# A two-layer recurrent trunk: gate product in four column groups, growth of the triangular inverse in two quarters of the array

## The edit

The gate weights are packed into 32 columns (eight used), and the eight products over the model dimension go to four groups of 32 output rows, two products in each. ACT copies the four partial sums out, and a product with a selecting matrix adds them and puts the gates into rows 0 and 32 of another bank. The gate rows on DVE move from behind tile 3 to behind tile 4. In the growth both results of a step land in the rows that their operands come from, in one bank that alternates with the step, and one ACT instruction copies them out instead of two. First growth makes one turned copy only. In the tail of the mixer one state's turn moves behind the growth, the low halves of the mLSTM output move behind the recurrence, the memory products change their order, and a masked operand is built by one POOL instruction instead of two.

```diff
@@ -172,7 +173,8 @@
 
         zflat = z[:, :, :].rearrange("p a b -> p (a b)")
 
-        gatew = area(OPEN + 2 * P, KT, CH)
+        gatew = area(OPEN + 2 * P, KT, CH // 2)
+        gate_parts = area(0, T, of=zflat)
         wa2, g2s = (area(OPEN + 2 * P + (i + 1) * DA, DA) for i in range(2))
 
         og = area(0, HB, T)
...
@@ -215,12 +217,7 @@
         ati = area(2560, NCH, NJ, CH, of=spare)
         t1 = area(2560 + NCH * NJ * CH, NCH, NJ, CH, of=spare)
         xx = zflat.rearrange("p (c x j n) -> p c x j n", c=NCH, x=2, j=NJ)
-        def xi(q, c, j):
-            return xx[PART[q], c, q, j, :]
-
-        def xti(q, c, j):
-            return xx[PART[1 - q], c, q, j, :]
-
+        xi, xti = xx[:, :, 0, :, :], xx[:, :, 1, :, :]
         bkt = [area(at, NJ, 2, NA) for at in (26184, 26696, 19144, 19656, 27208)]
         yr = area(7944, NCH, NJ, NA)
         slot = lambda c: (c + 1) % NCH
...
@@ -445,8 +442,14 @@
             pe.wait_ge(gatew_in.sem, gatew_in.by(L, 64))
             pe.wait_ge(xf_ready.sem, xf_ready.by(L, KT))
             for k in range(KT):
-                last = pe.matmul(bank[4][0:CH, 0:T], gatew[:, k, :], x[:, k, :], start=(k == 0), stop=(k == KT - 1))
+                rows = slice(32 * (k % 4), 32 * (k % 4) + 32)
+                last = pe.matmul(bank[4][rows, 0:T], gatew[:, k, :], x[:, k, :], start=(k < 4), stop=(k >= 4))
             last.then_inc(gates_mm.sem, 1)
+
+        def gates_added(pe, L):
+
+            pe.wait_ge(gates_copied.sem, gates_copied.by(L, 1))
+            pe.matmul(bank[5][0:CH, 0:T], gatesel[:, :], gate_parts, start=True, stop=True).then_inc(gates_mm.sem, 1)
 
         def lora_pair(pe, L, pair):
...
@@ -668,31 +671,25 @@
 
         LEVELS = [(lv, c) for lv in range(6) for c in range(NCH) if lv < NLV[c]]
 
-        def growth_bank(n):
-            return 2 * ((n + 1) % 2) if n < NCH else 2
-
         def first_growth(pe, L, c):
 
             pe.wait_ge(t1_ready.sem, t1_ready.by(L, c + 1))
             if c >= 2:
                 pe.wait_ge(x_copied.sem, x_copied.by(L, c - 1))
             for j in range(NJ):
-                for q, part in enumerate(PART):
-                    pe.matmul(bank[growth_bank(c) + q][part, j * CH:(j + 1) * CH], t1[part, c, j, :], ident[part, part],
-                              start=True, stop=True)
-                for q, part in enumerate(PART):
-                    last = pe.matmul(bank[growth_bank(c) + q][PART[1 - q], j * CH:(j + 1) * CH], ident[part, part],
-                                     t1[part, c, j, :], start=True, stop=True)
+                for part in PART:
+                    last = pe.matmul(bank[2 + c % 2][part, j * CH:(j + 1) * CH], xti[part, c, j, :],
+                                     ident[part, part], start=True, stop=True)
             last.then_inc(x_mm.sem, 1)
 
         def product(pe, L, n):
 
             lv, c = LEVELS[n]
-            pe.wait_ge(x_copied.sem, x_copied.by(L, max(LEVELS.index((lv - 1, c)) + 1, NCH - 1)))
+            pe.wait_ge(x_copied.sem, x_copied.by(L, LEVELS.index((lv - 1, c)) + 1))
             pe.wait_ge(t1_ready.sem, t1_ready.by(L, n - 1))
             for j in range(NJ):
-                for q, part in enumerate(PART):
-                    last = pe.matmul(bank[n % 2][PART[1 - q], j * CH:(j + 1) * CH], ati[part, c, j, :], xi(q, c, j),
+                for part in PART:
+                    last = pe.matmul(bank[n % 2][part, j * CH:(j + 1) * CH], ati[part, c, j, :], xi[part, c, j, :],
                                      start=True, stop=True)
             last.then_inc(t1_mm.sem, 1)
...
@@ -700,15 +697,16 @@
 
             lv, c = LEVELS[n]
             pe.wait_ge(t1_ready.sem, t1_ready.by(L, n + 1))
-            pe.wait_ge(x_copied.sem, x_copied.by(L, n))
+            pe.wait_ge(x_copied.sem, x_copied.by(L, n - 1))
+            if lv < NLV[c] - 1:
+                for j in range(NJ):
+                    for part in PART:
+                        pe.matmul(bank[2 + n % 2][part, j * CH:(j + 1) * CH], xti[part, c, j, :], t1[part, c, j, :],
+                                  start=True, stop=True)
             for j in range(NJ):
-                if lv < NLV[c] - 1:
-                    for q in range(2):
-                        pe.matmul(bank[2 + q][PART[q], j * CH:(j + 1) * CH], xti(q, c, j), t1[PART[1 - q], c, j, :],
-                                  start=True, stop=True)
-                for q in range(2):
-                    last = pe.matmul(bank[2 + q][PART[1 - q], j * CH:(j + 1) * CH], t1[PART[1 - q], c, j, :],
-                                     xti(q, c, j), start=True, stop=True)
+                for part in PART:
+                    last = pe.matmul(bank[2 + n % 2][part, (NJ + j) * CH:(NJ + j + 1) * CH], t1[part, c, j, :],
+                                     xti[part, c, j, :], start=True, stop=True)
             last.then_inc(x_mm.sem, 1)
 
         def scores_of_chunk(pe, L, c):
...
@@ -820,11 +818,12 @@
                     pe.wait_ge(r_ready.sem, r_ready.by(L, c))
                     rhs = rsb[:, :, :]
                 for j in range(NJ):
-                    for q, part in enumerate(PART):
-                        last = pe.matmul(bank[1][part, j * NA:(j + 1) * NA], xti(q, c, j), rhs[PART[1 - q], j, :],
+                    for part in PART:
+                        last = pe.matmul(bank[1][part, j * NA:(j + 1) * NA], xti[part, c, j, :], rhs[part, j, :],
                                          start=True, stop=True)
                 last.then_inc(u_mm.sem, 1)
                 if c == 0:
+                    left_over(pe, L, NLEFT - 2)
                     left_over(pe, L, NLEFT - 1)
                 if c == 1:
                     samples_memory_products(pe, L, 2)
...
@@ -858,6 +857,7 @@
             last.then_inc(ss_mm.sem, 1)
             samples_memory_after(pe, L, 0)
             samples_memory_after(pe, L, 1)
+            samples_memory_after(pe, L, 2)
             pe.wait_ge(sw_ready.sem, sw_ready.by(L, 1))
             pe.wait_ge(y_ready.sem, y_ready.by(L, NPC))
             for half, chunks_ in enumerate(((NPC, 0, 1, 2), (3,))):
...
@@ -869,7 +869,6 @@
                                              ident[part, part], start=True, stop=True)
             last.then_inc(y_back.sem, 1)
 
-            samples_memory_after(pe, L, 2)
             samples_memory_after(pe, L, 3)
 
         def tensor_mixers(pe, L):
...
@@ -912,7 +911,7 @@
         NUM_AT = (7, 12)
         SCORES_AT = (9, 14)
         HEAD_AT = (17, 18, 19, 20)
-        LEFT_AT = (21, 21, 22, 22, 23, 23, 24, 24, 25, 25, 25, 26, NSTEP)
+        LEFT_AT = (21, 21, 22, 22, 23, 23, 24, 24, 25, 25, 26, NSTEP, NSTEP)
 
 
         def rwkv_tile_previous(act, L, t):
...
@@ -1090,11 +1089,9 @@
 
             lv, c = LEVELS[n]
             act.wait_ge(x_mm.sem, x_mm.by(L, n + 1))
-            for q in range(2):
-                rows = slice(0, P) if lv < NLV[c] - 1 else PART[1 - q]
-                last = act.activation(xx[rows, c, q, :, :].rearrange("p j s -> p (j s)"), 
-                                      bank[growth_bank(n) + q][rows, 0:NJ * CH], ACT.Copy)
-            last.then_inc(x_copied.sem, 1)
+            lo, hi = int(lv == NLV[c] - 1), 1 + int(lv > 0)
+            act.activation(xx[:, c, lo:hi, :, :].rearrange("p x j s -> p (x j s)"),
+                           bank[2 + n % 2][:, lo * NJ * CH:hi * NJ * CH], ACT.Copy).then_inc(x_copied.sem, 1)
 
         SPREAD = (0, 1, 2, NPC, 3)
...
@@ -1221,10 +1218,10 @@
         def gate_rows(dve, L):
             stt, ts = dve.scalar_tensor_tensor, dve.tensor_scalar
 
-            dve.wait_ge(gates_mm.sem, gates_mm.by(L, 1))
+            dve.wait_ge(gates_mm.sem, gates_mm.by(L, 2))
             dve.wait_ge(gatew_in.sem, gatew_in.by(L, 64))
-            ts(row[:, 0, :], bank[4][0:HB, 0:T], gbias[:, 0:1], None, ALU.add)
-            ts(row[:, 1, :], bank[4][32:32 + HB, 0:T], gbias[:, 1:2], None, ALU.add)
+            ts(row[:, 0, :], bank[5][0:HB, 0:T], gbias[:, 0:1], None, ALU.add)
+            ts(row[:, 1, :], bank[5][32:32 + HB, 0:T], gbias[:, 1:2], None, ALU.add)
             dve.drain()
             stt(out=row[:, 2, :], in0=row[:, 1, :], scalar=-1.0, in1=row[:, 1, :], op0=ALU.mult,
                 op1=ALU.max).then_inc(absf_ready.sem, 1)
...
@@ -1545,6 +1542,7 @@
                 dve.wait_ge(u_mm.sem, u_mm.by(L, c + 1))
                 dve.tensor_copy(uv[PART[0], c, :, 0, :], heads4(bank[1])[PART[0]]).then_inc(u_ready.sem, 1)
                 if c == 0:
+                    left_over_done(dve, L, NLEFT - 2)
                     left_over_done(dve, L, NLEFT - 1)
                 if c == 1:
                     head_sums(dve, L, 0)
...
@@ -1568,9 +1566,6 @@
                 if c == 2:
                     dve.wait_ge(samples_mm.sem, samples_mm.by(L, 2))
                     tt(rsb_s[:, :, :], heads4(bank[3]), yr[:, slot(NPC), :, :], ALU.add).then_inc(rs_ready.sem, 1)
-                    dve.wait_ge(yb_hi.sem, yb_hi.by(L, 1))
```

(71 more changed lines are left out.)

## The computation

```python
def _layer(x, st, w):
    x = _layer_norm(ALPHA * x + 0.5 * _swiglu(x, w['ffn1_wg'], w['ffn1_wu'], w['ffn1_wd']), ...)
    p = x @ w['w_in']
    ya, shift, wkv = _rwkv7(p[..., :RWKV_COLS], ...)
    yb, conv, C, n, m = _mlstm(p[..., RWKV_COLS:], ...)
    mix = jnp.concatenate([ya, yb], axis=-1) @ w['w_out']
    x = _layer_norm(ALPHA * x + mix, w['ln2_g'], w['ln2_b'])
    x = _layer_norm(ALPHA * x + 0.5 * _swiglu(x, w['ffn2_wg'], w['ffn2_wu'], w['ffn2_wd']), ...)

# _rwkv7: the recurrence over the tokens of a head
def step(S, inp):
    r_t, w_t, k_t, v_t, kk_t, a_t = inp
    sa = jnp.einsum('bhvk,bhk->bhv', S, -kk_t)
    S = (S * w_t[:, :, None, :] + sa[..., None] * (kk_t * a_t)[:, :, None, :]
         + v_t[..., None] * k_t[:, :, None, :])
    return S, jnp.einsum('bhvk,bhk->bhv', S, r_t)

# _mlstm: eight more columns of p are the input and forget gates of four heads
qk_pre, v, o_pre, i_pre, f_pre = jnp.split(p, MLSTM_SPLITS, axis=-1)
log_i = i_pre + i_bias
log_f = jax.nn.log_sigmoid(f_pre + f_bias)
```

## Where the time went without the edit

| | |
|---|---|
| median of three runs | 1619.48 us (1609.27 to 1620.91) |
| profiled execution, its own time | 1619.01 us |
| its span | 1617.3 us |
| PE busy | 1529.2 us (95%) |
| DVE busy | 837.1 us (52%) |
| ACT busy | 698.0 us (43%) |
| POOL busy | 375.7 us (23%) |
| chain that ended last | PE 87%, DVE 5%, ACT 5% |
| PE busy of the stretch 399 to 407 us (first growth) | 5.56 of 8 us, ACT 7.18 |
| PE busy of the stretch 407 to 458 us (growth) | 47.24 of 51 us |
| PE busy of the stretch 477 to 512 us (mostly recurrence) | 31.14 of 35 us |

### Its profile

One profiled execution on the slowest core, in us unless ns is written; L12 is line 12 of the kernel. 1 busy time (PEld: TensorE's weight loads), 2 busy tenths in 40 slices (PEclk: granted clock), 3 DMA queues, 4 the chain that ended last, 5 costly groups with the idle time before them and its releaser, 6 DMA issues.

```text
span 1617.3 us, 34931 instructions
## 1 busy us (share of the span) xinstructions
PE 1529.2 (95%) x13914; PEld 1465.1 (91%) x13914; DVE 837.1 (52%) x1313; ACT 698.0 (43%) x1215; POOL 375.7 (23%) x390
## 2 busy tenths in 40 slices
PE   7999998999899899999899999989989998999995
PEld 7999997998877899999799999979978787999994
DVE  4444345677366654444454444365944576444343
ACT  4333335666435453333353333367564255333332
POOL 6222460012231422222122222000131323222110
PEclk9999999999988999999999999999999699999998
DMA  7454552443113455544345544434430433555430
GB/s 207 144 155 143 160 154 78 119 118 81 29 50 108 133 154 145 154 144 149 117 130 151 147 143 157 143 88 110 104 82 3 115 105 112 165 145 153 145 116 32
DMA packets 307945, 197.75 MB, mean 122 GB/s; under 512 B 7616, under 2 KB 283104, under 8 KB 307840
## 3 DMA queue, kind: packets, MB, share of 16 engines
q1 hardware_dynamic: 304224, 189.64, 40.1%
q0 software_dynamic: 3616, 6.62, 1.7%
HBM read 187.46 MB, written 8.78 MB: 121 GB/s over the span
## 4 chain that ended last, share of the span: by engine, by line
PE 87%; DVE 5%; ACT 5%; DVEq 1%; issue 1%; POOL 1%; ACTq 0%; DMA 0%; POOLq 0%
PE bank L1970 24%; PE bank L1971 24%; PE bank L1972 24%; PE bank L2013 1%; PE bank L695 1%; ACT x L2198 1%; PE bank L600 1%; DVEq L2337 1%; PE bank L576 1%; PE bank L437 1%; POOL xl L2440 1%; DVE xl L2328 1%; PE bank L707 1%; PE bank L2050 1%; DVE z L2319 1%
## 5 line engine op out<-in xcount | busy, mean ns | idle before, releaser
L2296 DVE TENSOR_TENSOR wlo<-raw,whi 128x1024 fp32r<-128x1024 f32 x340 | 426.9, 1258 | 414.5 <-ACT whi L2174 413.3
L2174 ACT ACTIVATE whi<-raw 128x1024 fp32r<-128x1024 f32 x340 | 359.2, 1059 | 574.7 <-PE bank L1972 567.6
L1970 PE MATMUL bank<-xh,whi 128*128 128x320 f32 x1896 | 591.5, 312 | 9.4 <-DVE wlo L2296 8.4
L1971 PE MATMUL bank<-xl,whi 128*128 128x320 f32 x1896 | 588.0, 310 | 0.0
L1972 PE MATMUL bank<-xh,wlo 128*128 128x320 f32 x1896 | 588.0, 310 | 0.0
L1970 PEld LDWEIGHTS bank<-xh,whi 128*128 128x128 f32 x1896 | 357.9, 189 | 14.5 <-issue 6.7
L1971 PEld LDWEIGHTS bank<-xl,whi 128*128 128x128 f32 x1896 | 358.0, 189 | 0.5
L1972 PEld LDWEIGHTS bank<-xh,wlo 128*128 128x128 f32 x1896 | 357.9, 189 | 0.0
L2450 POOL TENSOR_TENSOR hl<-scratch,hh 128x320 f32 x88 | 146.6, 1666 | 529.5 <-DVE scratch L2361 529.4
L1970 PE MATMUL bank<-hh,whi 128*128 (+1 forms) x704 | 218.4, 310 | 0.7 <-ACT vec L2216 0.7
L1972 PE MATMUL bank<-hh,wlo 128*128 (+1 forms) x704 | 217.2, 309 | 0.0
(11 more groups left out here) (369 smaller groups left out, 1748.0 us busy)
## 6 DMA issues: line engine op xcount, KB each, us to landing
raw<-in_ffn_wg SPq DMA_DIRECT2D x88, 512.0 KB, 3.8
raw<-in_ffn_wu SPq DMA_DIRECT2D x88, 512.0 KB, 3.8
raw<-in_ffn_wd SPq DMA_DIRECT2D x88, 512.0 KB, 3.6
raw<-in_w_in SPq DMA_DIRECT2D x60, 512.0 KB, 3.8
raw<-in_w_out SPq DMA_DIRECT2D x16, 512.0 KB, 5.6
raw<-in_state_C SPq DMA_DIRECT2D x8, 512.0 KB, 6.1
out_s_C<-raw SPq DMA_DIRECT2D x8, 512.0 KB, 3.2
ring<-in_state_wkv POOLq DMA_DIRECT2D x2, 1024.0 KB, 8.5
```

Source lines behind the costliest of these rows:

```text
L1970: pe.matmul(out, w_hi, hi, start=start, stop=False)
L1971: pe.matmul(out, w_hi, lo, start=False, stop=False)
L2174: act.activation(whi[:, slot, :], raw[:, slot, :], ACT.Copy).then_inc(hi_ready.sem, 1)
L2296: dve.tensor_tensor(wlo[:, slot, :], raw[:, slot, :], whi[:, slot, :].bitcast(F32), ALU.subtract).then_inc(lo_ready.sem, 1)
```

## Forecast, written ahead of the run

The prediction took TensorE as the limit nearly everywhere the change acts. Growth +14 us, gates 0 and waits -12 us summed to about +2 us, giving 1621 us with a range from 1609 to 1634 us.

## Timing with the edit

The edit cost 0.68% of the run time.

The changed kernel takes 1626.26 us (median of 13 runs, 1621.22 to 1629.78), the kernel before 1614.64 us beside it (13 runs, 1601.95 to 1620.91). The ratio is 1.0068, with a 95% interval from 1.0051 to 1.0085: 11.6 us slower by the medians. One execution of the kernel before, among the 19 beside the last two runs further down, took 2230.82 us at a mean clock of 0.628; it isn't in their ratios.

A forecast was written before the change was run, and what follows sets the result against it.

The forecast's parts named there:

- within 1%: Whole kernel: the case that its time changes by no more than 1% either way, chance 0.79.
- -2.8 us a layer: Gate product: 4.5 us becomes 1.1 us in four column groups, plus 0.6 us for the selecting product.
- about +3.0 us for the gate rows: TensorE's decay product: a new wait each layer, as DVE does the gate rows only after mixing tile 4.
- Gates together: 0: Gate part: the shorter products (-2.8 us a layer) and the new wait for DVE (about 3.0 us) cancel.
- +14 us: Growth: both results in two diagonal quarters take about 0.86 instead of 0.46 us, in 17 steps of two layers.
- 1.7 us a layer of waits for ACT: Growth: alternating its bank with the step removes most of TensorE's 1.7 us of waits on ACT.
- The sentence on the other side in the forecast: Growth has slack: copies hide its longer products, half of the 14 us isn't paid, all waits go; 1612 us.
- about 6 us a layer less of waits: TensorE's waits on POOL, ACT and DVE, with the moved turn and memory products: -12 us in all.
- the value masks: Building them earlier should remove TensorE's wait of 2.0 us on POOL.
- the low halves (1.1 us): Recurrence: moving them out frees 1.1 us in front of L824, the 1.48 us DVE operation.
- the moved turn: The turn moved behind the growth: a gain of about 1 us, within the roughly 6 us a layer.
- the rest of the waits: Waits besides growth's on ACT: masks 2.0 us, low halves 1.1, turn about 1, memory product perhaps 0.5 net.

The follow-up runs named there:

- the last two runs further down: The whole change without its gate part (1616.1 us, ratio 1.0004), and the same with the normaliser state's turn back between the last growth steps (1608.36 us, 0.9964).

## Review

### Why the prediction was nearly right in the sum and wrong in three terms

**The total.** 1621 us was forecast with a range from 1609 to 1634, and a loss of 2 us on the 1619.48 us known then; the kernel took 1626.26 us, a ratio of 1.0068 and 11.6 us more than the 1614.64 us of the kernel before beside it. The range holds it, and "within 1%" was the likeliest case. That the sum came out near is in part luck: three of its parts were off by 8 to 18 us each, one forecast too high and two too low.

**The main cause of the loss is the gate part, which was forecast to cost nothing.** With the gate part alone in the kernel before the time was 1626.06 us and the ratio 1.0068, as with the whole change; with everything but the gate part it was 1616.1 us and 1.0004. The forecast had -2.8 us a layer for the tiled product with its selecting product, and about +3.0 us for the gate rows that now come behind tile 4's mixing. Both are in the trace: the product takes 1.28 us instead of 4.52, the selecting product 0.75 us, and TensorE stands for 3.2 us in front of the decay product. What failed is the sum "Gates together: 0". It had left out that the selecting product waits for ACT's copy of the partial sums, 2.2 us, behind a table load (1.28 us) and three activations that ACT has at that place. From the gate product to the decay product it took 14.80 us instead of 11.69, +3.1 us in each layer and +6.2 us in all. What more the gate part lost, 1.4 us by the medians and up to 5 us by the ratio, isn't placed by the trace. That the wait for DVE is most of it was shown by one swap: with the gate rows ahead of the mixing at tile 4 the time was 1619.67 us and the ratio 1.0014, and the stretch took 12.14 us in the second layer.

**Growth: the longer products cost what was forecast, and the clock, which was left out, gave more back.** The forecast was that two results in two quarters of the array need 0.4 us more in each of 17 steps of two layers, +14 us, against 1.7 us a layer of waits for ACT that go. A double step takes 0.93 us instead of 0.52, as said, and at the same granted clock of 0.98 TensorE was busy 7.0 us longer in the new growth than in the old (70.06 against 63.06 us) and the growth was 4.3 us longer (73.13 against 68.87). But the growth part alone made the kernel faster, 1610.27 us and 0.9953, where the forecast's terms for it come to about +10 us. The step of the forecast that failed is that it took the clock as given, though the page of the kernel before shows digits below 9 in its clock row, and the growth ran at 0.89 and 0.87. With the growth part alone the mean clock rose from 0.9655 to 0.976, and the recurrence behind the growth, which ran at 0.82 and 0.81 before, ran at 1.00 in both layers and was 4.5 and 3.7 us shorter. The sentence on the other side in the forecast (slack in the growth hides the longer products, 1612 us) named another mechanism: they weren't hidden.

The growths themselves show the higher clock too. In the kernels with the old form (both results through four quarters) the eight growths ran at 0.85 to 0.98, six of them at 0.89 or less; in those with the new form at 0.91 to 1.00, seven of eight at 0.95 or more. Whether the longer products do it or the waits that went with them (TensorE idle for 5.6 us of the old growth in either layer, for 3.1 and 4.0 us of the new one) isn't separated: the run that should have told put all products of one result ahead of the other's, and its products didn't get longer.

The clock of the recurrence goes with the wait for DVE that TensorE has at the turn of the mLSTM's normaliser state, just ahead of the recurrence or in its first step. In the 16 profiled layers (two of each of eight kernels) it was 1.6 or 2.1 us in five, and in all five the clock fell during that wait or soon behind it (recurrence at 0.74 to 0.78). It was 1.1 or 1.2 us in eight: in four of them the clock fell there (0.77 to 0.82), in four only later (0.90 and 0.95). It was nothing in three, and in all three the recurrence ran at 1.00, the two layers with the growth part alone among them. No run changed this wait and nothing else, so that it makes the clock fall is argued from these layers and not shown; and why the clock fell at once in four of the eight layers with nearly the same wait and not in the other four isn't settled.

The Trainium skill, "TensorE: Matmul & The Clock Gate", section "HAM oscillation — how this bites in real kernels", says that a loop whose matmul bursts are shorter than the waits between them sends the engine back to its slow clock again and again. The measured rows agree in direction, as the fall goes with waits of TensorE; but here a single wait of 1.6 or 2.1 us stood in front of it, in a growth in which TensorE is busy for over nine tenths of the time.

**The waits: they went nearly as forecast, and one move cost what no wait shows.** The forecast was about 6 us a layer less of waits; by the lists for growth and recurrence they fell from 11.6 to 6.5 us in the first layer. The waits for ACT's copies in the growth (1.7 us) went, that for the value masks (2.0 us) shrank to 0.9 us on another operand, the recurrence no longer waits for DVE behind the low halves (1.1 us), and the product that turns the outputs back no longer waits for DVE (1.2 us). The term that failed is the moved turn, a small product that turns the mLSTM's normaliser state and went from between the last growth steps into the first step of the recurrence. It had been put down as a gain of about 1 us a layer. In the growth it had waited 1.2 us; in the recurrence TensorE waits 2.1 us for it, ahead of the first chunk's state product. With it back between the growth's steps, and without the gate part, the kernel took 1608.36 us instead of 1616.1. The length of the wait is the small part of that. In the first layer the turn put back still waited 1.6 us, the clock fell as before, and growth and recurrence together took 113.22 us instead of 113.58. In the second it didn't wait, the recurrence ran at 1.00 instead of 0.74, and they took 103.83 us instead of 113.59. With the turn in the recurrence, it waited 2.1 us and the recurrence ran at 0.74 to 0.78 in all four profiled layers.

**How the terms add up.** Gate part +0.68%, growth part -0.47%, moved turn about +0.4% (1.0004 over 0.9964), the rest about 0: +0.6 to +0.7%, against a measured +0.68%. Each of these has an interval of 0.2 to 0.4% on either side. In us, the forecast had 0 for the gates, about +10 for the growth with its waits for ACT, and about -9 for the rest of the waits; measured were +8 to +11, -8, and about +8 (1.0004 over 0.9953). Growth and tail nearly cancelled, in the forecast and in the runs, with the signs exchanged, and what was left to see is the gate part.

### What to carry to other kernels

When a producer on another engine moves one place down in its queue, count from its new place to the first consumer: here the same three operations, one tile later, cost 3.2 us a layer while the product they belong to became 3.2 us shorter. An extra hop (copy out, add) is priced by the queue in front of the copy, not by the copy's 0.41 us: here the product behind it waited 2.2 us. And where the granted clock of a stretch is below 1.00, compare stretches at the same clock before putting a price on the work, and the mean clock over several executions beside it: here a part did 7 us more of products a layer and the kernel was 8 us faster. Span times clock is a rough measure only, as the waits for other engines don't stretch with TensorE's clock: with the growth part alone the recurrence took 31.64 us at 1.00 where it had taken 36.15 us at 0.82, and the product of the two rose from 29.6 to 31.6 us though it has the same 729 records. A short wait just ahead of a stretch is to be read together with the granted clock behind it, where it can cost more than its own length. When windows are compared, look also at what lies between them: a wait that moved out of one looks like a gain.

### What the runs showed of the hardware that was not expected

- Records of products issued one behind the other start interleaved when they use different quarters of the array. With all of one result's products ahead of the other's, the second series' records start 0.25 us behind the first series' while that one still has records to start, and 32 records take 0.55 us, close to 0.52 us when they alternate. The Trainium skill, "TensorE: Matmul & The Clock Gate", section "The mechanism", says that matmuls start and end strictly in program order; the records of this trace differ in their starts (L711 at 410.50, L707 again at 410.66), and the measurement decides.
- Four products of 128 by 32 run side by side: 16 records of 320 columns in 1.28 us, where 16 records of 128 by 64, all in the same 64 output rows, took 4.52 us. The Trainium skill, "TensorEngine Tiling (Array Packing)", section "Available Configurations", lists four tiles for this shape, and the trace agrees: 3.5 times as fast.
- The same products ran at very different granted clocks in one execution: the growth at 0.85 in one layer (80.74 us) and at 0.98 in the other (72.09 us). Over ten to 31 executions the mean clock was 0.9655 before, 0.9641 for the gate part alone, 0.9685 for the change without its gate part, 0.9737 for that with the turn put back, and 0.976 for the growth part alone; the first two can't be told apart, as single executions spread by 0.01.
- A single short wait of TensorE went with a long stretch at the half clock. In all five profiled layers in which TensorE stood 1.6 or 2.1 us in front of the normaliser's turn the clock fell during that wait or soon behind it, and in the change without its gate part it then stayed down for about 20 us of a recurrence of 39.48 us; in the three layers without that wait it stayed at 1.00, and the recurrence took 29.59 to 32.20 us.
